# First token tile's head preparation moved into the input projection, whose last two units are interleaved

### What is the reference?

```python
proj = rms_norm(x, norm1) @ w_in              # one projection: r, k, v, low-rank columns, q, k, v of attention
xs = p + (shifted - p) * mu                   # token shift of the recurrent columns
w_log = -softplus(-(w0 + tanh(wl) @ w2)) - 0.5; decay = exp(-exp(w_log))
a = sigmoid(a0 + al @ a2)
kk = k * k_k; kk = kk * rsqrt(max(sum(kk * kk), 1e-24))     # per head
k_eff = k * (1 + (a - 1) * k_a)
S, y = scan(wkv_step, ...)                    # the recurrence, chunked in tiles of 128 tokens by the kernel
# then attention, output projection, residual, squared-ReLU MLP, residual
```

### What was edited?

Tile 0's preparation is done in the first stage: its matmuls follow the first and third products of the last two units, its ScalarE, VectorE and GpSimd work stands beside these units. The last two units (positions 18 and 19) are interleaved, group by group, and the attention values' unit, formerly at position 5, becomes the last. Both units' weights have to be split before the first of their products. The input's high and low parts are laid out by token groups, so that the prepared buffers can lie over the first weight buffer and the first token group. In the second stage the setup (kept rows, state loads, masks, zeros) follows the first pair products or goes into the first step.

```diff
+        with ExitStack() as ctx:
+            sizes = dict(AR1=1024, Bt=512, Kt=512, Z2=1024, L2=1024, enL=512, SQ=512, BB=512, KE=512, AR0=1024)
+            prep = {name: sb(name, [P, n], F32, ctx) for name, n in sizes.items()}
...
-        w_hi = sb("w_hi", [P, 2, KT, P], F32R, ctx)
+        w_hi0 = sb("w_hi0", [P, KT, P], F32R, ctx)
+        x_first = sb("x_first", [P, 2, KT, 384], F32R, ctx)
+        w_hi1 = sb("w_hi1", [P, KT, P], F32R, ctx)
         w_lo = sb("w_lo", [P, 2, KT, P], F32R, ctx)
-        x_hi = sb("x_hi", [P, KT, T], F32R, ctx)
-        x_lo = sb("x_lo", [P, KT, T], F32R, ctx)
+        x_rest = sb("x_rest", [P, 2, 2, KT, 384], F32R, ctx)
+        w_hi = (w_hi0, w_hi1)
+
+        def x_part(n, g):
+
+            return x_first[:, n] if g == 0 else x_rest[:, n, g - 1]
...
-        FIRST = 8
+        FIRST = 7
+        PAIR = (18, 19)
...
+                fetch(PAIR[1], 1, V_AT * P)
...
+                pool.wait_ge(ps["L_ok"].sem, ps["L_ok"].n(0))
+                pool.tensor_tensor(L2[:, 512:1024], L2[:, 0:512], Z2[:, 0:512], ALU.subtract).then_inc(ps["lx_ok"].sem, 1)
...
+                        if g == 2 and isinstance(pos, int) and pos == PAIR[0] - 1:
+                            hi(PAIR[1], 1)
...
+                def evac_last(pos, g, u):
+
+                    c, n = GROUPS[g]
+                    act.wait_ge(acc_full.sem, in_pair(pos, g))
+                    act.activation(proj[:, u, c:c + n], bank[3 * (pos % 2) + g][:, 0:n], ACT.Copy).then_inc(acc_read.sem, 1)
+
...
+                evac_last(18, 0, 11)
+                evac_last(19, 0, 19)
+                first_keys()
+                first_sigmoid()
+                evac_last(18, 1, 11)
+                first_norm()
+                evac_last(19, 1, 19)
+                first_decay()
+                evac_last(18, 2, 11)
+                evac_last(19, 2, 19)
...
+                lo(17, 1)
+                mix(16, 9)
+                lo(18, 0)
+                lo(19, 1)
+                mix(17, 10)
+
+                ez, ke_ok = ps["ez"], ps["ke_ok"]
+                dve.wait_ge(acc_full.sem, in_pair(PAIR[1], 0))
+                dve.tensor_tensor(q4(BB[:]), k0, per_pair("kk"), ALU.mult).then_inc(ps["kk0_ok"].sem, 1)
+                for n, (name, bias_) in enumerate((("zw*", "w0"), ("za*", "a0"))):
+                    dve.wait_ge(f.full_of(name), f.nth(name, -2))
+                    dve.tensor_tensor(q4(Z2[:, 512 * n:512 * n + 512]), q4(bank[f.bank(name)][:]), per_pair(bias_), ALU.add).then_inc(f.read_of(name), 1)
+                dve.wait_ge(masks_in.sem, 64)
+                dve.wait_ge(ez.sem, ez.n(0, 2))
+                dve.tensor_tensor_scan(L2[:, 0:512], reset[:], Z2[:, 0:512], 0.0, ALU.mult, ALU.add).then_inc(ps["L_ok"].sem, 1)
...
+                mix(18, 11)
...
+                def first_z():
+
+                    pe.wait_ge(ln_ok.sem, ln_ok.n(14))
+                    pe.wait_ge(s["wa_in"].sem, 32)
+                    pe.wait_ge(mixed.sem, mixed.n(3))
...
+                def first_kk():
+
+                    pe.wait_ge(ps["kksq_ok"].sem, ps["kksq_ok"].n(0))
+                    pe.wait_ge(f.read_of("kk*"), f.before("kk*", -2))
+                    pe.matmul(bank[f.bank("kk*")][:], ones_bd[:], SQ[:], start=True, stop=True).then_inc(f.full_of("kk*"), 1)
+
+                for pos in PAIR:
+                    pe.wait_ge(wlo_ok.sem, wlo_ok.n(pos))
+                for g in range(3):
+                    for pos in PAIR:
+                        pe.wait_ge(acc_read.sem, acc_read.n(pos - 2, g))
+                        product(pos, pos % 2, g, range(KT)).then_inc(acc_full.sem, 1)
+                        if (pos, g) == (18, 0):
+                            first_z()
+                        elif (pos, g) == (18, 1):
+                            first_kk()
...
+                if first:
+                    setup.tensor_states(pe)
+                    pe.wait_ge(setup.kv_c.sem, setup.kv_c.n(1))
+                    pe.wait_ge(setup.last_c.sem, setup.last_c.n(0))
+                    pe.wait_ge(setup.st_c.sem, setup.st_c.n(0))
+                    pe.wait_ge(setup.weighted.sem, setup.weighted.n(0))
+                    pe.wait_ge(setup.zeroed.sem, setup.zeroed.n(2))
...
-            for b in range(8):
-                pe.sem_inc(f.full[b], 1)
-                pe.sem_inc(f.read[b], 1)
-            pe.wait_ge(s["wa_in"].sem, 32)
-            prep_z(0)
-            prep_kk(0)
-            setup.tensor(pe)
             pairs_b(0)
             pairs_k(0)
+            setup.tensor(pe)
             prep_z(1)
-            pe.wait_ge(setup.masks_in.sem, 64)
-            pe.wait_ge(setup.st_c.sem, setup.st_c.n(0))
-            pe.wait_ge(setup.weighted.sem, setup.weighted.n(0))
-            pe.wait_ge(setup.zeroed.sem, setup.zeroed.n(1))
-            pe.wait_ge(setup.gate_in.sem, 16)
-            pe.wait_ge(setup.meta_in.sem, 128)
...
+                if first:
+                    setup.scalar_states(act)
...
-            prep_sq(0)
-            sig_exp(0)
-            sig_log(0)
-            sig_out(0)
-            act.wait_ge(setup.zeroed.sem, setup.zeroed.n(0))
-            norm_log(0)
-            norm_exp(0)
-            prep_exp(0)
+            stage(0)
             setup.scalar(act)
-            stage(0)
             sig_exp(1)
...
-            prep_kk0(0)
-            prep_z(0)
-            setup.weights(dve)
-            dve.wait_ge(setup.masks_in.sem, 64)
-            prep_scan(0)
-            prep_ke0(0)
-            prep_norm(0)
-            prep_bb(0)
-            prep_bt(0)
-            prep_ar(0)
-            prep_ar_r(0)
-            prep_ke(0)
-            prep_kt(0)
-            dve.wait_ge(setup.zeroed.sem, setup.zeroed.n(3))
+            dve.wait_ge(setup.zeroed.sem, setup.zeroed.n(0))
             masked_b(0)
             masked_k(0)
             inverse_x(0)
             prep_z(1)
             prep_rk(0)
+            setup.weights(dve)
             setup.sinks(dve)
-            dve.wait_ge(setup.zeroed.sem, setup.zeroed.n(1))
+            dve.wait_ge(setup.zeroed.sem, setup.zeroed.n(2))
...
-            prep_lx(0)
+            inverse_start(0)
             prep_hat(0)
-            inverse_start(0)
+            setup.zeros(pool)
```

More of the change, by code:

```diff
@@ L83, in build_program @@
         wa = sb("wa", [P, 512], F32, biased, "right")
+        tri, lvl, reset, id2, tiny = (sb(name, [P, n], F32, biased, "right") for name, n in
+                                      dict(tri=2 * 64, lvl=289, reset=512, id2=64, tiny=1).items())
+        with ExitStack() as ctx:
+            sizes = dict(AR1=1024, Bt=512, Kt=512, Z2=1024, L2=1024, enL=512, SQ=512, BB=512, KE=512, AR0=1024)
+            prep = {name: sb(name, [P, n], F32, ctx) for name, n in sizes.items()}
+        ps = {name: sem(name) for name in (
+            "ez L_ok lx_ok enl_ok el_ok kk0_ok kksq_ok kkrn kkn_ok b_ok ke_ok bt_ok kt_ok ar_ok").split()}
+        ps["ez"].per, ps["ke_ok"].per = 3, 2
         def col(name, t=0, n=1):
@@ L155, in phase_project, with in_pair, q4, per_pair @@
         w_cols = i["w_in"].rearrange("(k p) c -> p k c", p=P)
-        FIRST = 8
+        FIRST = 7
+        PAIR = (18, 19)
+        ps, f = s["ps"], s["fills"]
+        AR0, Bt, Kt, Z2, L2, enL, SQ, BB, KE = (s["prep"][n] for n in "AR0 Bt Kt Z2 L2 enL SQ BB KE".split())
+        tiny, reset, wa, masks_in = s["tiny"], s["reset"], s["wa"], s["masks_in"]
+        def in_pair(pos, g):
+            return 3 * PAIR[0] + 2 * g + 1 + PAIR.index(pos)
+        def q4(ap):
+            return ap.rearrange("p (a t) -> p a t", a=4)
+        def per_pair(name):
+            return col(name, 0, 4).unsqueeze(2).to_broadcast([P, 4, P])
+        r0, k0 = proj[:, 0:4, 0:P], proj[:, 4:8, 0:P]
         def toeplitz(hl, offset, step_q, n):
@@ L199, in _ @@
                 sp.dma_start(s["wa"][64:128], i["a2"]).then_inc(s["wa_in"].sem, 16)
+                for dst, src in ((reset, "c_reset"), (s["tri"], "c_tri"), (s["lvl"], "c_lvl"), (s["id2"], "c_id2")):
+                    sp.dma_start(dst[:], i[src]).then_inc(masks_in.sem, 16)
                 fetch(4, 0, K_AT * P)
-                fetch(5, 1, V_AT * P)
-                fetch(6, 0, 12 * P)
-                fetch(7, 1, 13 * P)
+                fetch(5, 1, 12 * P)
+                fetch(6, 0, 13 * P)
                 sp.wait_ge(bvec_out.sem, 16)
@@ L217, in _ @@
                 for v, e in enumerate((EPS, LNX_EPS, 1.0, -0.5)):
-                    last = pool.memset(eps[:, v:v + 1], e)
-                last.then_inc(pads.sem, 1)
+                    pool.memset(eps[:, v:v + 1], e)
+                pool.memset(tiny[:], 1e-35).then_inc(pads.sem, 1)
                 pool.dma_start(rel, i["rel"]).then_inc(b_in.sem, 16)
@@ L314, in _ @@
                     k += 3
[L315 to L320, removed]
+                with act.Fori(1, 5) as it:
+                    hi(it * 2 + FIRST, 1, it * 16 + 96)
+                    evac(it * 2 + (FIRST - 1), 0, it * 2 - 1)
```

(136 more changed lines are left out.)

42 lines of the change are left out of this document (24 added, 18 removed).

### What did one profiled run look like?

How to read it: one execution, slowest core, us unless ns; L and a number is a source line. 1 busy time by engine, 2 the same in 40 slices (tenths; PEclk the granted TensorE clock), 3 DMA queues, 4 the chain that set the end, 5 groups by cost and what they waited for, 6 DMA issues and landing times.

```text
span 1515.7 us, 37142 instructions
## 1 busy us (share of the span) xinstructions
PE 1454.9 (96%) x15784; PEld 1386.0 (91%) x15784; DVE 720.9 (48%) x1216; ACT 555.6 (37%) x1105; POOL 159.7 (11%) x171
## 2 busy tenths in 40 slices
PE   6999999689999999899899999999999999999998
PEld 5999999568778887799899999999999999999998
DVE  6113333368777875334553335433354333543335
ACT  7442321236666755523432322223222232222321
POOL 3000000124333432311100000000000000000000
PEclk9999999889999999999999999999999999999999
DMA  7121110100000001321121011110111101111003
GB/s 194 38 52 42 42 42 28 28 10 4 4 4 5 4 18 41 96 84 43 56 71 41 28 55 55 41 42 28 55 55 39 44 28 55 55 36 47 28 0 119
DMA packets 82200, 66.58 MB, mean 44 GB/s; under 512 B 14625, under 2 KB 74187, under 8 KB 82091
## 3 DMA queue, kind: packets, MB, share of 16 engines
q1 hardware_dynamic: 80187, 64.39, 14.3%
q10 hardware_dynamic: 1840, 0.53, 0.2%
q0 software_dynamic: 64, 0.03, 0.0%
HBM read 59.55 MB, written 5.44 MB: 43 GB/s over the span
## 4 chain that ended last, share of the span: by engine, by line
PE 50%; DVE 0%; ACT 0%; issue 0%
PE bank L106 17%; PE bank L108 17%; PE bank L107 16%; PE bank L2385 1%; DVE xn L2094 0%; ACT upper L2101 0%; DVE proj L2313 0%; DVE a_low L2107 0%; PE bank L2072 0%; ACT proj L2082 0%; DVE hT L2302 0%; ACT proj L2084 0%; DVE r_low L2107 0%
## 5 line engine op out<-in xcount | busy, mean ns | idle before, releaser
L106 PE MATMUL bank<-upper,w_first 128*128 128x384 f32 (+1 forms) x840 | 276.8, 330 | 4.3 <-DVE a_low L2107 2.9
L108 PE MATMUL bank<-upper,w_first 128*128 128x384 f32 (+1 forms) x840 | 275.1, 328 | 0.0
L2302 DVE TENSOR_TENSOR hT<-hT,bank 128x384 f32<-128x384 f32 (+1 forms) x384 | 198.6, 531 | 122.2 <-PE bank L108 119.6
L106 PE MATMUL bank<-u_hi,dw_hi 128*128 128x384 f32 (+1 forms) x768 | 250.7, 326 | 0.0
L108 PE MATMUL bank<-u_hi,dw_lo 128*128 128x384 f32 (+1 forms) x768 | 250.4, 326 | 0.0
L107 PE MATMUL bank<-u_lo,dw_hi 128*128 128x384 f32 (+1 forms) x768 | 250.3, 326 | 0.0
L2295 DVE TENSOR_TENSOR u_lo<-xn,u_hi 128x320 fp32r<-128x320 f32 (+1 forms) x96 | 51.5, 537 | 295.5 <-ACT u_hi L2257 295.5
L106 PEld LDWEIGHTS bank<-upper,w_first 128*128 128x128 f32 x840 | 158.6, 189 | 5.6 <-DVE a_low L2107 3.2
L106 PE MATMUL bank<-x_hi,w_hi 128*128 128x384 f32 (+1 forms) x480 | 160.2, 334 | 0.0
L108 PEld LDWEIGHTS bank<-upper,w_first 128*128 128x128 f32 x840 | 158.5, 189 | 0.0
L107 PE MATMUL bank<-x_lo,w_hi 128*128 128x384 f32 (+1 forms) x480 | 158.4, 330 | 0.0
(11 more groups left out here) (304 smaller groups left out, 2370.1 us busy)
## 6 DMA issues: line engine op xcount, KB each, us to landing
w_stage<-in_w_up SPq DMA_DIRECT2D x32, 512.0 KB, 4.5
proj<-in_w_down SPq DMA_DIRECT2D x32, 512.0 KB, 4.2
proj<-in_x SPq DMA_DIRECT2D x18, 512.0 KB, 5.4
w_stage<-in_w_in SPq DMA_DIRECT2D x16, 512.0 KB, 3.8
w_stage<-in_w_in SPq DMA_DIRECT2D x8, 256.0 KB, 4.5
out_y_prompt<-w_stage SPq DMA_DIRECT2D x4, 512.0 KB, 2.6
w_stage<-in_w_out SPq DMA_DIRECT2D x6, 256.0 KB, 2.9
w_stage<-in_w_out SPq DMA_DIRECT2D x12, 128.0 KB, 3.8
```

The source lines that it names most:

```text
L106: pe.matmul(out, hi, x_hi, start=first, stop=False)
L108: return pe.matmul(out, lo, x_hi, start=False, stop=last)
L2302: dve.tensor_tensor(hT[:, m, c:c + n], hT[:, m, c:c + n], bank[dn_bank(b, j)][:, 0:n], ALU.add).then_inc(dn_add.sem, 1)
```

### How fast was the old version?

| | before |
|---|---|
| time, median of 3 | 1515.6 us (1514.18 to 1516.73) |
| profiled execution: its own time | 1517.51 us |
| profiled execution: its span | 1515.7 us |
| PE busy in the span | 1454.9 us (96%) |
| PE busy from 240 to 270 us | 30.00 of 30 us |
| PE busy from 270 to 290 us | 13.35 of 20 us |
| PE busy, 290 to 300 and 300 to 310 us | 5.21 and 4.49 of 10 us |
| PE busy, 310 to 320, 320 to 330, 330 to 340 us | 7.36, 9.47 and 8.14 of 10 us |
| PE busy from 350 to 380 us | 29.31 of 30 us |
| granted TensorE clock, the five stretches of 10 us from 290 to 340 us | 0.67, 0.64, 0.70, 0.79, 1.00 |

### What happened to the run time?

The edit saved 0.59% of the run time.

The kernel takes 1507.1 us with the change and took 1516.9 us before (medians of 16 runs each); the ratio is 0.9941, 95% interval 0.9928 to 0.9954. That is 0.59% faster, 9.0 us of 1516.9, with 7.0 to 10.9 us as the bounds of the interval; the two medians themselves lie 9.8 us apart.

A forecast was written before the change was run, and what follows sets the result against it. TensorE was taken to set the time where the change acts. Of 17 us saved from its hole, four costs totalling 7.5 us left 9.5 us, so 1506.1 us; it expected 1506 us, range 1500 to 1511.5 us.

The forecast's parts named there:

- TensorE sets the time, and what shortens its hole reaches the end: Projection's end to first step: TensorE is busy except for a 21.1 us hole, so shortening it should shorten the kernel.
- Of the 21.1 us hole from the last copy to the first pair products some 4 us stay, so 17 us are saved: Between projection and tile 0's pair products: copy, change of block and TensorE's entry keep 4 us, saving 17 us.
- TensorE stands 2.4 us before the interleaved pair of units, for the last unit's weights: Before units 18 and 19: the weights' slot is free only after unit 17, costing 2.4 us with the signals.
- The preparation's matmuls delay the projection by 2.5 us: In the projection: the preparation's own matmuls, moved out of the hole, delay it by about 2.5 us.
- The setup costs 2.6 us in the first step: In the first step: setup formerly hidden costs 1.1 us of VectorE for masks and 1.5 us for state loads and copies.
- The clock may recover earlier and give up to 4 us: From 290 to 330 us: the granted clock, 0.64 to 0.79, may recover earlier, giving up to 4 us more.
- The strongest way to the other side: Preparation outlasts the pair, last shift 6 us late, and the first step waits another 5 us; ends at about 1517 us.
- The other half of that way: In the first step: another 5 us of waiting for setup loads and zeros.

### Why was the prediction right?

The forecast was 1506 us, 9.5 us less than 1515.6; the change gave 9.0 us (0.9941 of 1516.9), and the trace 10.4 us up to the solve of the first step (321.48 us, before 331.84 us), where the affected work ends.

The main cause of the outcome is that tile 0's preparation no longer stands between the projection's last product and the first pair products. With the preparation put back alone, and all else changed, the kernel took 1519.9 us, 1.0021 times the kernel before, against 0.9941 with it hidden: the hidden preparation is worth 12.1 us, give or take some 3 us, and everything else in the change together costs 3.2 us.

Point by point:

- *TensorE sets the time, and what shortens its hole reaches the end.* It held: 10.4 us ahead at the solve, 10.6 us ahead where the MLP begins.
- *Of the 21.1 us hole from the last copy to the first pair products some 4 us stay, so 17 us are saved.* This term was mis-sized: 1.1 us stay and 20.0 us are saved. The prediction read 6.7 us from the last copy, at 283.39 us, to TensorE's entry at 290.06 us, and took off 2.7 us for the token shift. The shift was the last work of the old stage and ended at 286.94 us, and VectorE began the new stage at 287.47 us, 4.1 us behind the copy's start. TensorE began 2.6 us after it, behind sixteen semaphore increments at the head of its second stage (the trace names its own line 1070 as what it waited for), which the change moved to the start of the first. Now the shift ends 0.3 us before the last copy begins, the increments are gone from there, and the change of block itself is a stand of 1.1 us.
- *TensorE stands 2.4 us before the interleaved pair of units, for the last unit's weights.* It stood 2.51 us, and with the wait for these weights moved behind the pair's first product that stand vanished and the pair products came 2.8 us earlier.
- *The preparation's matmuls delay the projection by 2.5 us.* From the start of the last unit's weight split to the last copy it took 28.96 us, where the same two units took 24.09 us before: 4.9 us, as the two terms together said. Of it 2.51 us are the stand, some 2.1 us the matmuls (the distance of the copies around them is 5.03 instead of 3.7 us, and 9.2 instead of 8.3 us) and the rest, 0.2 us, a slower first product. A further 0.8 us of later last copy is there before the pair; that start varies from 259.1 to 260.1 us among the kernels run.
- *The setup costs 2.6 us in the first step.* This term was mis-sized too: it cost about 5.1 us (3.3 for masks, 1.8 for states), and the step grew by only 3.9 us because the clock gave something back. The masks were priced at the 1.1 us that they took before; with the centring matrix, under GpSimd's work, they took 3.49 us, where the kernel before had 1.37 us for both, in the hole. Some 3.3 us of it lie on the chain to the first inverse product, before which TensorE waited 5.04 us instead of 1.52 us. The loaded states, priced at 1.5 us with their copies, took 1.76 us of TensorE (303.88 to 305.64 us, a stand of 0.75 us in it).
- *The clock may recover earlier and give up to 4 us.* It gave about 1.2 us. At the start of the step it was at full speed, where the kernel before had half speed: the first pair products took 1.10 instead of 1.99 us, 0.9 us on the chain. While TensorE waited for the masks the clock fell, at 299 us, which cost 0.7 us behind the first inverse product, and it rose again earlier in the work, which gave 1.0 us.

So the sum came out because misses nearly cancelled, which was luck: 3.0 us more out of the hole and 1.2 us from the clock, against 2.5 us more for the setup and 0.8 us before the pair.

The strongest way to the other side, a preparation that doesn't end within the pair, was not near: VectorE's last operation of it ended 3.3 us before the last copy began, and it did so too when the projection ended 3 us sooner, since it moved along with the products. The other half of that way, a first step that waits another 5 us for the setup, came near: the step's wait for the first inverse product grew by 3.5 us, for the masks and not for loads or zeros.

### What carries over to other kernels?

A hole between two stages is made of several things, and an operation that stands at the end of the old stage (here a token shift that ended some 3.5 us after the last copy began) or a row of semaphore increments at the head of the new one can make an engine's entry into the next look expensive. List what each engine does in the hole before pricing what stays. And what was free in the hole is not free elsewhere: setup work of 1.4 us became 3.5 us on the chain when it moved to a place where another engine was at work, so give it idle time of its own engine further on, and look at what the other engine does there: moved to where GpSimd did nothing, the masks took 1.2 us, though the solve came only 1.0 us sooner.

### What did the runs show of the hardware?

VectorE's small operations lengthen under GpSimd's. The four masks and the centring matrix, all on 128x128 elements, took 1.09 and 0.28 us in the kernel before, 2.34 and 1.15 us in the changed kernel while GpSimd worked on `kh`, zeros, a small copy and `Tr`, and 0.87 and 0.29 us when they were moved to where GpSimd did nothing; two copies of 64x4 elements took 0.33 us or, under `kh` and the zeros behind it, 1.88 us. GpSimd pays as well: `kh` took 1.06 us in the kernel before and 1.56 us in the changed kernel. The Trainium skill, "SBUF — State Buffer", section "Who interferes with whom", says that VectorE and GpSimd share one pair of ports as an exclusive lock, held for a whole instruction, that copies and `tensor_scalar` can take it in a two-port mode, and that a VectorE operation with two inputs in SBUF contends with a GpSimd instruction that reads SBUF. The lengths here agree with it, and so does an end: the centring matrix, begun at 298.46 us, ended at 299.61 us, just behind GpSimd's `Tr` (299.47 us). Which of the two held the pair in the other cases no row shows.

The same stand of TensorE did not always lower its clock. Before the pair it stood 2.5 us in the changed kernel, with the masks moved into the first step, and with the preparation put back. In the first two the granted clock stayed at 1.00. In the third the windows show this (width, busy time of each engine, granted clock, DMA share, GB/s):

```profile
262.00:263.00 1.00, 1.00 (x9) 1.00 (x8) 0.93 (x5) 0.00 (x0) 0.00 (x0) 1.00 0.00 0
263.00:264.00 1.00, 1.00 (x5) 1.00 (x5) 1.00 (x1) 0.00 (x0) 0.00 (x0) 0.52 0.06 16
264.00:265.00 1.00, 1.00 (x5) 1.00 (x5) 0.34 (x1) 0.00 (x0) 0.00 (x0) 0.50 0.00 0
265.00:266.00 1.00, 1.00 (x5) 1.00 (x4) 0.00 (x0) 0.00 (x0) 0.00 (x0) 0.50 0.00 0
266.00:267.00 1.00, 1.00 (x7) 1.00 (x7) 0.00 (x0) 0.00 (x0) 0.00 (x0) 0.78 0.00 0
```

The clock fell to half, 1.2 of 2.4 GHz, only after the products had begun again, for about 3.2 us, and the first product of the pair reached its copy 1.5 us later after the weight split than in the changed kernel (7.95 against 6.42 us). The kernels have the same products before the stand and differ in what comes later, so a stand of 2.5 us cost 1.5 us more in one execution and nothing more in two others. What decided it no run shows.
